# The next unit's two score tiles, their scaling and the side products take other places within a unit

## The chip, the core and the metric

The kernel runs on one core of a Trainium2 chip, in one launch. The metric is the device time of that launch in microseconds (us), lower being better. Beside the total, a profile of one execution is given: what each engine did and waited for. The engines are TensorE (PE in the rows; its weight loads are PEld), VectorE (DVE), ScalarE (ACT), GpSimd (POOL) and SyncE (SP), which issues the DMAs.

## What is computed

A four-layer encoder, one inference step, for 1024 prompt tokens and 32 sample tokens that have 512 cached positions. Layer i takes the mixer "ABCA"[i]:

```python
h = rmsnorm(x, norm_g[i]);  u = h @ w_in            # mixer columns, 4 memory queries, gate
A: softmax(q k^T / 8 + rel_bias, band of 8 chunks) v             # 12 heads
B: (softmax(q1 k1^T) - lam * softmax(q2 k2^T)) v, then rmsnorm   # 6 heads with two keys each
C: latent attention, k and v made from a latent, rotary part     # 12 heads
m = softmax(mq mk^T / 8) mv                                      # memory, 4 heads
x = x + (concat(mixer, m) * silu(gate)) @ w_out[i]
```

The matrices are float32. The kernel splits each operand into a high part (rounded to the matmul's type) and the low rest, and adds three products: high with high, high with low, low with high.

## The kernel before, in words

Each layer has 8 jobs of two heads (B: one head with two keys): two memory jobs (kind M), then six of the layer's kind. A job has five **units** (`units_of`): four of 256 prompt queries, in the order 0, 2, 1, 3 of the prompt for A, B and C, and at the end one of the 32 sample tokens. Below they are u0 to u4. A unit has two **tiles** of 128 queries (u4: one tile of 32) and n **chunks** of keys: A 2, 5, 4, 5, 1; B 1, 3, 2, 4, 1; C 2, 6, 4, 8, 1; M 2, 2, 2, 2, 1.

A unit goes through these steps:

- `scores` ("S", L1382): per tile, the scores of both lanes on TensorE. VectorE adds the bias and finds the row's limit (L1153), ScalarE takes the exponentials and their sums (L955). A tile of over 512 keys takes both PSUM banks of a lane, so the next tile's scores wait for its L1153.
- "N" (L1165 to L1177): VectorE scales the tile's probabilities by the inverse sums; for B it also subtracts the second lane (L1169 to L1173).
- `turn` (L1394): per chunk, TensorE transposes up to four blocks of probabilities into one of two PSUM banks; ScalarE copies the high part (L964), VectorE makes the low part (L1183). A turn waits for the low part of the turn before the last one. The unit's first turn waits for N of both its tiles.
- `times_v` ("pv", L1424): probabilities times values for a chunk, as soon as its low part is made; "evac" (L1207, B: L1202) multiplies the result into the gate.

Beside these run the products for the next job, called **side products** (`part`, L1361): q, k, v in three pieces each (C: uqe, uqo, ck, cv, 15 pieces), each of 24 matmuls (C: 9 or 6) into one PSUM bank that ScalarE reads out (L874). `BESIDE` deals them to the five units: 2, 2, 2, 2, 1 (C: 3, 4, 4, 3, 1; a memory job next: 1, 1, 1, 0, 0). When a weight has served its last piece, the weight two further on is split: ScalarE writes `w_hi` (L914), GpSimd `w_lo` (L1227). The values are turned as well (`v_turn`, L1406, L973, L1191); cached values are cast by "vconv" (L1140); "conv" (L1135, L1245) splits the next job's q and k; "bsum" and "bmul" (L1434, L985, L988, L1214) are B's norm; "rot" (L1020 to L1023) is C's rotation.

Every engine runs its own instructions strictly in the order of one list, `Plan.order`, which `Plan.unit` writes. So a step that stands earlier in the list is ahead of all later ones on each engine that has a share in it, and every such engine must get through it before what follows. In a unit of n chunks the list before has, per chunk c: turn(c), then of chunk 0 the last pv of the unit before, its evac and the scores of the next unit's tile 0; then the pieces of side products; then pv(c-1). The scores of the next unit's tile 1 stand at chunk 2 (n of 4 or more) or at chunk 1 (n of 2 or 3). N of tile 0 stands at chunk 2 (n of 4 or more) or at the unit's end, N of tile 1 always at its end. With two side products and five chunks, the first is cut over chunks 0 and 1, the second over chunks 2, 3 and 4.

Of the kernel before, what the change touches and what calls it, by code (L numbers as in the profile page):

```python
# [194 lines left out]
class Plan:  # L195
# [158 lines left out]
            order.append(("bmul", last))  # L354

    def unit(self, u, prev, nxt, sides, jobs):
        order = self.order
        job, n = u.job, len(u.chunks)
        at = job.units.index(u)
        following = next((j for j in jobs if j.n == job.n + 1), None)  # L360
        parts = [[] for _ in range(n)]
        for i, s in enumerate(sides):
            own = list(range(n))[n * i // len(sides):n * (i + 1) // len(sides)] or [n * i // len(sides)]
            for p, c in enumerate(own):
                parts[c].append((s, p, len(own)))
        second = 2 if n >= 4 else min(1, n - 1)
        two = nxt is not None and len(nxt.tiles) == 2
        turns = [] if job is jobs[0] else list(range(len(V_TURNS[job.kind])))
        after_b = prev is not None and prev.job.kind == "B"
        if at == 4 and following is not None:  # L370
            order.append(("bprep", following))
        for c in range(n):
            self.turn(u, c)
            if c == 0 and prev is not None:
                self.times_v(prev, len(prev.chunks) - 1)
                order.append(("evac", prev))
            if at == 0 and c == 0:
                if turns:
                    self.v_turn(job, 0)
                if following is not None:  # L380
                    order.append(("kload", following))
            if c == 0 and nxt is not None:
                self.scores(nxt, 0)
            if at == 3 and following is not None:
                if c == 0:
                    order.append(("bload", following))
                else:
                    if c <= 2:
                        order.append(("conv", following, c - 1))
            if two and c == second:  # L390
                if second >= 2:
                    order.append(("N", nxt, 0))
                if n == 1:
                    self.scores(nxt, 1)
            for x in parts[c]:
                self.part(*x)
            if two and c == second and n > 1:
                self.scores(nxt, 1)
            if after_b and c == 0:
                self.sum_of_squares(prev)  # L400
            if c > 0:
                self.times_v(u, c - 1)
            if after_b and c == min(1, n - 1):
                order.append(("bmul", prev))
            if at == 0 and len(turns) > 1 and c == min(1, n - 1):
                self.v_turn(job, 1)
            if at == 1 and c < len(turns) - 2:
                self.v_turn(job, c + 2)
            if at == 1 and c == 0 and job is not jobs[0] and job.kind in "AB":
                order.append(("vconv", job))  # L410
            if at == 1 and c == n - 1 and following is not None:
                order.append(("vload", following))
            if nxt is not None and not two and c == min(1, n - 1):
                order.append(("N", nxt, 0))
        if at == 3 and following is not None and n == 2:
            order.append(("conv", following, 1))
        if two:
            if second < 2:
                order.append(("N", nxt, 0))
            order.append(("N", nxt, 1))  # L420


def course():
# [1138 lines left out]
```

How the kernel before makes its waits and increments, by code:

```python
    def sync_program(sp):  # L717
# [1 line left out]
                         (lam[:, :], lambda_in.partition_broadcast(128))):  # L719
            sp.dma_start(dst, src).then_inc(consts_loaded.mark("consts", by=16), 16)
        sp.dma_start(mem_x, mem_in).then_inc(mem_loaded.mark("mem", by=16), 16)
        norm_key = None
        for item in plan.order:
            name = item[0]
            if name == "wload":
                n = item[1]
                source, index, kt, late = plan.weights[n]
                if late:
                    sp.wait_ge(*operand_lo.upto(plan.last_job[KINDS.index("C")].n, 1))
                if n >= 2:
                    sp.wait_ge(*wlo_made.upto(n - 2))
                src = dict(w8=w8, wc_q=wc_q, wc_kv=wc_kv)[source][index]
# [4 lines left out]
                _, ph, what, more = item  # L737
                if what == "norm":
                    norm_key = ph
                    for n, step in enumerate(norm_plan(more["what"], more.get("layer", 0))[3]):
                        if step[4] is not None:
                            sp.wait_ge(*normed.upto(ph, n))
                            sp.dma_start(step[4], raw[n % 2][:, 0:TOK]).then_inc(
                                normed_stored[n % 2].mark(ph, n, by=16), 16)
                elif what == "xsum":
                    sp.wait_ge(*normed.upto(norm_key, 31))
                    sp.dma_start(y_sb[:, 0:2, :], x_in[:, 0:2, :]).then_inc(x_head_loaded.mark("x", by=16), 16)
                elif what == "xsummed":
```

## Time and profile before

| | us |
|---|---|
| median of 3 runs (lowest to highest) | 3669.54 (3668.95 to 3675.02) |
| the profiled execution, its own time | 3669.48 |
| its span | 3667.6 |
| TensorE busy | 2939.5, 80% of the span |
| VectorE busy | 1550.0, 42% |
| ScalarE busy | 1227.0, 33% |
| GpSimd busy | 837.0, 23% |
| mean clock granted to TensorE | 0.877 of full |

The span is what the trace covers, 1.9 us less than the execution's own time. TensorE's two clock levels are 1.2 and 2.4 GHz; the granted clock of a stretch is the mean over it as a share of the higher level. A row of the timeline has the start, the duration, engine, line, operation and count; the bracket at its end is how long the engine had been idle before, and what released it. Line numbers are those of the kernel before; in the changed kernel all lines behind `Plan.unit` stand one lower.

### The profile page before, as it was taken

How to read it: one execution, taken by the hardware profiler on the slowest of the kernel's cores; microseconds unless marked ns; L12 is line 12 of the kernel's file. 1: busy time of each engine (PE TensorE's matmuls, PEld its weight loads, DVE VectorE, ACT ScalarE, POOL GpSimd, SP SyncE). 2: the span in 40 equal slices, each digit the busy share in tenths (PEclk: the TensorE clock that was granted, in tenths of full speed). 3: DMA queues.
4: the chain of work that ended last, by engine and by line, in shares of the span. 5: the costliest groups of instructions: out<-in, count | busy, mean ns of one | idle time of the engine just before them, and what ended most of it. 6: DMA issues, size and time to landing. Idle time of an engine off the chain costs nothing.

```text
span 3667.6 us, 46359 instructions
## 1 busy us (share of the span) xinstructions
PE 2939.5 (80%) x18786; PEld 2713.4 (74%) x18786; DVE 1550.0 (42%) x3502; ACT 1227.0 (33%) x2680; POOL 837.0 (23%) x434
## 2 busy tenths in 40 slices
PE   5888899979978777768887767776769888899977
PEld 4877888878967666657886756666659887888867
DVE  6124555542044444453205055555552214555552
ACT  3323444432233333333223233333332223344431
POOL 6412112204211111111420221211022412121212
PEclk8998999989989888878997977878779998999989
DMA  3211111122101111102210000000003111111111
GB/s 140 90 35 46 37 46 53 41 76 71 54 21 50 41 41 41 41 30 83 81 46 19 19 25 6 8 6 6 2 24 106 60 41 37 46 46 40 50 63 65
DMA packets 55892, 167.90 MB, mean 46 GB/s; under 512 B 6464, under 2 KB 14272, under 8 KB 55168
## 3 DMA queue, kind: packets, MB, share of 16 engines
q1 hardware_dynamic: 55680, 164.94, 13.3%
q8 instruction: 149, 2.44, 0.3%
q14 instruction: 63, 0.52, 0.0%
HBM read 131.13 MB, written 33.79 MB: 45 GB/s over the span
## 4 chain that ended last, share of the span: by engine, by line
PE 65%; DVE 17%; ACT 10%; issue 3%; POOL 3%; DMA 1%; SPq 0%; DVEq 0%; ACTq 0%
PE acc L1361 32%; PE scores L1382 8%; PE acc L1340 8%; PE acc L1424 7%; PE turned L1394 5%; ACT prob L955 5%; DVE prob L1176 3%; DVE prob L1153 3%; PE scores L1293 2%; POOL h_split L1235 2%; DVE pt_split L1183 2%; DVE prob L1177 2%; DVE raw L1041 2%; ACT pt_split L964 1%; POOL w_lo L1227 1%
## 5 line engine op out<-in xcount | busy, mean ns | idle before, releaser
L1361 PE MATMUL acc<-h_split,w_hi 128*128 128x352 f32 (+3 forms) x5116 | 1308.8, 339 | 98.8 <-POOL w_lo L1227 42.4
L1361 PEld LDWEIGHTS acc<-h_split,w_hi 128*128 128x128 f32 x5116 | 920.8, 199 | 137.6 <-POOL w_lo L1227 45.4
L1227 POOL TENSOR_TENSOR w_lo<-w_raw,w_hi 128x1024 fp32r<-128x1024 f32 (+2 forms) x172 | 392.5, 2285 | 2144.9 <-ACT w_hi L914 2144.8
L1361 PE MATMUL acc<-h_split,w_lo 128*128 128x352 f32 (+3 forms) x2558 | 846.1, 331 | 0.0
L1394 PE MATMUL turned<-ident,prob 128*128 128x128 f32 (+2 forms) x1866 | 318.2, 299 | 414.2 <-DVE prob L1177 286.5
L1183 DVE TENSOR_TENSOR pt_split<-turned,pt_split 128x512 fp32r<-128x512 f32 (+4 forms) x564 | 301.6, 552 | 687.4 <-ACT pt_split L964 686.7
L955 ACT ACTIVATE prob<-prob,stat 128x256 f32<-128x256 f32 (+9 forms) x576 | 386.5, 672 | 591.1 <-DVE stat L1153 591.1
L1394 PEld LDWEIGHTS turned<-ident,prob 128*128 128x128 f32 (+2 forms) x1866 | 232.8, 155 | 462.5 <-DVE prob L1177 313.0
L1424 PE MATMUL acc<-pt_split,v_split 128*64 128x256 f32 (+4 forms) x3486 | 496.6, 286 | 50.1 <-DVE pt_split L1183 49.1
L1361 PEld LDWEIGHTS acc<-h_split,w_lo 128*128 128x128 f32 x2558 | 506.2, 198 | 0.0
L1424 PEld LDWEIGHTS acc<-pt_split,v_split 128*64 128x64 f32 (+1 forms) x3486 | 417.1, 164 | 81.1 <-DVE pt_split L1183 57.0
L964 ACT ACTIVATE pt_split<-turned 128x512 fp32r<-128x512 f32 (+4 forms) x564 | 260.5, 482 | 550.8 <-PE turned L1394 547.8
L1153 DVE CUSTOM_DVE_ANT_0 prob<-scores,bias 128x256 f32<-128x256 f32 (+9 forms) x576 | 341.4, 633 | 237.9 <-PE scores L1382 234.6
L1382 PE MATMUL scores<-k_split,q_split 64*128 64x512 f32 (+10 forms) x2196 | 352.6, 392 | 48.0 <-issue 24.6
L1382 PEld LDWEIGHTS scores<-k_split,q_split 64*128 64x128 f32 (+3 forms) x2196 | 228.2, 213 | 121.3 <-issue 70.6
L1340 PE MATMUL acc<-h_split,w_hi 128*128 128x352 f32 x1152 | 280.1, 327 | 9.2 <-POOL w_lo L1227 9.2
L914 ACT ACTIVATE w_hi<-w_raw 128x1024 fp32r<-128x1024 f32 (+2 forms) x172 | 166.4, 971 | 299.1 <-PE acc L1340 219.7
L1340 PEld LDWEIGHTS acc<-h_split,w_hi 128*128 128x128 f32 x1152 | 203.3, 192 | 10.2 <-issue 10.2
L1135 DVE CAST q_split<-q_raw 128x256 fp32r<-128x256 f32 (+1 forms) x52 | 28.0, 539 | 385.3 <-ACT q_raw L874 385.3
L1340 PE MATMUL acc<-h_split,w_lo 128*128 128x352 f32 x576 | 187.2, 325 | 0.0
L1293 PE MATMUL scores<-h_split,w_hi 128*128 128x352 f32 x512 | 134.4, 347 | 51.1 <-POOL h_split L1235 38.5
L1176 DVE TENSOR_SCALAR prob<-prob,stat 128x256 f32<-128x256 f32 (+9 forms) x234 | 144.5, 617 | 8.3
(102 smaller groups left out, 2703.1 us busy)
## 6 DMA issues: line engine op xcount, KB each, us to landing
w_raw<-w SPq DMA_DIRECT2D x148, 512.0 KB, 3.5
x_scr<-y_sb SPq DMA_DIRECT2D x24, 528.0 KB, 5.2
y_sb<-x_scr SPq DMA_DIRECT2D x24, 528.0 KB, 5.4
bias<-rel_in SPq DMA_DIRECT2D x24, 320.0 KB, 3.4
raw<-kcache SPq DMA_DIRECT2D x18, 256.0 KB, 3.7
v_cache<-vcache SPq DMA_DIRECT2D x18, 256.0 KB, 3.7
y_sb<-x_in SPq DMA_DIRECT2D x8, 528.0 KB, 5.4
y_out<-raw SPq DMA_DIRECT2D x8, 528.0 KB, 2.7
```

Source lines behind the costliest of these rows:

```text
L955: act.activation(p, p, ACT.Exp, scale=-1.0, bias=stat[0:tile.rows, i:i + 1], accum_out=stat[0:tile.rows, 8 + i:9 + i]).then_inc(exps_ready ...
L964: ins = act.activation(pt[0:rows, chunk.p % 2, 0, c0:c0 + n], t_ps[chunk.a % 2][0:rows, c0:c0 + n], ACT.Copy)
L1153: dve.tensor_tensor_reduce(out=prob[0:tile.rows, at:at + tile.width], in0=s_ps[lane][0:tile.rows, tile.at:tile.at + tile.width], in1=bias[ ...
L1176: dve.tensor_scalar(p[0], p[0], inverse[0], None, ALU.mult)
L1183: ins = dve.tensor_tensor(pt[0:rows, chunk.p % 2, 1, c0:c0 + n], t_ps[chunk.a % 2][0:rows, c0:c0 + n], pt[0:rows, chunk.p % 2, 0, c0:c0 + ...
L1227: pool.tensor_tensor(w_lo[:, n % 2, 0:wide], w_raw[:, n % 2, 0:wide], w_hi[:, n % 2, 0:wide].bitcast(F32), ALU.subtract).then_inc(wlo_made ...
L1293: ins = pe.matmul(pair_banks[3 * i + c][:, 0:n], (w_hi, w_lo)[ws][:, w % 2, 128 * k:128 * k + 128], x[:, xs, k, a:a + n], start=k == 0 and ...
L1340: ins = pe.matmul(acc[i % 2][:, 0:n], (w_hi, w_lo)[ws][:, w % 2, 128 * k:128 * k + 128], h_v[:, xs, k, a:a + n], start=k == 0 and y == 0, ...
L1361: ins = pe.matmul(acc[s.bank][:, 0:s.cols], (w_hi, w_lo)[ws][:, w, 128 * k:128 * k + 128], x(xs, k), start=k == 0 and y == 0, stop=k == s. ...
L1382: ins = pe.matmul(s_ps[lane][0:tile.rows, tile.at + col:tile.at + col + n], q[rows, qs, tile.q0:tile.q0 + tile.rows], k[rows, ks, key:key ...
L1394: ins = pe.transpose(t_ps[chunk.a % 2][0:n, to:to + rows], prob[0:rows, at:at + n], ident[0:rows, 0:rows])
L1424: ins = pe.matmul(acc[0][0:width, dst:dst + w], v_sp[0:n, vs, block, 64 * lane:64 * lane + width], pt[0:n, chunk.p % 2, ps, src:src + w], ...
```

## The change

The steps are the same; only `Plan.unit` is rewritten, and with it the order of the list. In chunk 0 it now writes: turn(0), the last pv and the evac of the unit before, the scores of the next unit's tile 0, the value turn, the first side product, the scores of tile 1, the other side products of that chunk. From chunk 1 on: turn(c), then N of tile 0 (at chunk 1, n over 2), pv(c-1), N of tile 1 (at chunk 2), conv, and only then side products. Units of one and two chunks still have both N at their end. A side product is issued whole, in chunk n*i//len(sides). B's sum of squares stands one chunk later and its last multiplication later still.

```diff
--- before.py
+++ after.py
@@ -354,16 +354,14 @@
             order.append(("bmul", last))
 
     def unit(self, u, prev, nxt, sides, jobs):
+
         order = self.order
         job, n = u.job, len(u.chunks)
         at = job.units.index(u)
         following = next((j for j in jobs if j.n == job.n + 1), None)
         parts = [[] for _ in range(n)]
         for i, s in enumerate(sides):
-            own = list(range(n))[n * i // len(sides):n * (i + 1) // len(sides)] or [n * i // len(sides)]
-            for p, c in enumerate(own):
-                parts[c].append((s, p, len(own)))
-        second = 2 if n >= 4 else min(1, n - 1)
+            parts[n * i // len(sides)].append((s, 0, 1))
         two = nxt is not None and len(nxt.tiles) == 2
         turns = [] if job is jobs[0] else list(range(len(V_TURNS[job.kind])))
         after_b = prev is not None and prev.job.kind == "B"
@@ -371,53 +369,54 @@
             order.append(("bprep", following))
         for c in range(n):
             self.turn(u, c)
-            if c == 0 and prev is not None:
-                self.times_v(prev, len(prev.chunks) - 1)
-                order.append(("evac", prev))
-            if at == 0 and c == 0:
-                if turns:
+            if c == 0:
+                if prev is not None:
+                    self.times_v(prev, len(prev.chunks) - 1)
+                    order.append(("evac", prev))
+                if nxt is not None:
+                    self.scores(nxt, 0)
+                if at == 0 and turns:
                     self.v_turn(job, 0)
-                if following is not None:
+                if at == 0 and following is not None:
                     order.append(("kload", following))
-            if c == 0 and nxt is not None:
-                self.scores(nxt, 0)
-            if at == 3 and following is not None:
-                if c == 0:
+                if at == 3 and following is not None:
                     order.append(("bload", following))
-                else:
-                    if c <= 2:
-                        order.append(("conv", following, c - 1))
-            if two and c == second:
-                if second >= 2:
+                if parts[0]:
+                    self.part(*parts[0][0])
+                if two:
+                    self.scores(nxt, 1)
+                for x in parts[0][1:]:
+                    self.part(*x)
+                if n == 1 and nxt is not None:
+                    order += [("N", nxt, t) for t in range(len(nxt.tiles))]
+                if at == 1 and job is not jobs[0] and job.kind in "AB":
+                    order.append(("vconv", job))
+            else:
+                if c == 1 and n > 2 and nxt is not None:
                     order.append(("N", nxt, 0))
-                if n == 1:
-                    self.scores(nxt, 1)
-            for x in parts[c]:
-                self.part(*x)
-            if two and c == second and n > 1:
-                self.scores(nxt, 1)
-            if after_b and c == 0:
+                self.times_v(u, c - 1)
+                if c == 2 and two:
+                    order.append(("N", nxt, 1))
+                if at == 3 and following is not None and c in (1, 3 if n > 4 else 2):
+                    order.append(("conv", following, 0 if c == 1 else 1))
+                for x in parts[c]:
+                    self.part(*x)
+            if after_b and c == min(1, n - 1):
                 self.sum_of_squares(prev)
-            if c > 0:
-                self.times_v(u, c - 1)
-            if after_b and c == min(1, n - 1):
+            if after_b and c == min(3, n - 1) and n != 2:
                 order.append(("bmul", prev))
             if at == 0 and len(turns) > 1 and c == min(1, n - 1):
                 self.v_turn(job, 1)
             if at == 1 and c < len(turns) - 2:
                 self.v_turn(job, c + 2)
-            if at == 1 and c == 0 and job is not jobs[0] and job.kind in "AB":
-                order.append(("vconv", job))
             if at == 1 and c == n - 1 and following is not None:
                 order.append(("vload", following))
-            if nxt is not None and not two and c == min(1, n - 1):
-                order.append(("N", nxt, 0))
+        if n == 2 and nxt is not None:
+            order += [("N", nxt, t) for t in range(len(nxt.tiles))]
+        if n == 2 and after_b:
+            order.append(("bmul", prev))
         if at == 3 and following is not None and n == 2:
             order.append(("conv", following, 1))
-        if two:
-            if second < 2:
-                order.append(("N", nxt, 0))
-            order.append(("N", nxt, 1))
 
 
 def course():
```

What the engines now find in their order, at three places. (`pt_split` is the high and low part of turned probabilities, `turned0` and `turned1` the two banks of the turns, `acc1` the bank of the side products, `prob` the scores and probabilities, `raw0` and `raw1` v and k, `b_rstd` B's norm.)

ScalarE, an A job, unit u2 (4 chunks; the next unit's tiles are 640 keys wide). Before:

```order
L964 ACTIVATE pt_split_68<-turned0 128x512 [waits pv_done,turned]
L955 ACTIVATE prob_62,stat_75<-prob_62,stat_75 128x640 [waits scores_biased] x2
L964 ACTIVATE pt_split_68<-turned1 128x512 [waits pv_done,turned]
L874 ACTIVATE raw1_60<-acc1 128x352 [waits side_ready]
L964 ACTIVATE pt_split_68<-turned0 128x512 [waits pv_done,turned]
L955 ACTIVATE prob_62,stat_75<-prob_62,stat_75 128x640 [waits scores_biased] x2
L964 ACTIVATE pt_split_68<-turned1 128x128 [waits pv_done,turned]
```

Now:

```order
L963 ACTIVATE pt_split_68<-turned0 128x512 [waits pv_done,turned]
L954 ACTIVATE prob_62,stat_75<-prob_62,stat_75 128x640 [waits scores_biased] x2
L873 ACTIVATE raw1_60<-acc1 128x352 [waits side_ready]
L954 ACTIVATE prob_62,stat_75<-prob_62,stat_75 128x640 [waits scores_biased] x2
L963 ACTIVATE pt_split_68<-turned1 128x512 [waits pv_done,turned]
L963 ACTIVATE pt_split_68<-turned0 128x512 [waits pv_done,turned]
L873 ACTIVATE raw1_60<-acc1 128x352 [waits side_ready]
L913 ACTIVATE w_hi_52<-w_raw_51 128x1024 [waits w_loaded1]
L963 ACTIVATE pt_split_68<-turned1 128x128 [waits pv_done,turned]
```

Both pairs of exponentials now stand ahead of the copy of the turn of chunk 1, and the last side product's read and the weight's high part ahead of the copy of chunk 3.

ScalarE, the same job's last unit u4, with the first unit of the next job to prepare (tiles of 128 and 256 keys). Before:

```order
L955 ACTIVATE prob_62,stat_75<-prob_62,stat_75 128x128 [waits scores_biased] x2
L955 ACTIVATE prob_62,stat_75<-prob_62,stat_75 128x256 [waits scores_biased] x2
L874 ACTIVATE raw0_59<-acc1 128x352 [waits side_ready]
L914 ACTIVATE w_hi_52<-w_raw_51 128x1024 [waits w_loaded0]
L964 ACTIVATE pt_split_68<-turned0 128x512 [waits pv_done,turned]
```

Now:

```order
L954 ACTIVATE prob_62,stat_75<-prob_62,stat_75 128x128 [waits scores_biased] x2
L873 ACTIVATE raw0_59<-acc1 128x352 [waits side_ready]
L913 ACTIVATE w_hi_52<-w_raw_51 128x1024 [waits w_loaded0]
L954 ACTIVATE prob_62,stat_75<-prob_62,stat_75 128x256 [waits scores_biased] x2
L963 ACTIVATE pt_split_68<-turned0 128x512 [waits pv_done,turned]
```

The second tile's exponentials now stand behind the read of the side product and the high part of a weight.

VectorE, a B job, unit u0 (1 chunk; the next unit's tiles are 640 and 768 keys wide), from B's last multiplication on. Before:

```order
L1214 TENSOR_TENSOR y_sb_50<-y_sb_50,b_rstd_66 128x32 [waits b_rooted,o_read]
L1191 TENSOR_TENSOR v_split_56<-turned0,v_split_56 128x512 [waits turned_hi]
L1165 RECIPROCAL stat_75<-stat_75 128x2 [waits exps_ready]
L1169 TENSOR_SCALAR stat_75<-stat_75,small_76 128x1 [waits recips_ready]
L1171 TENSOR_SCALAR prob_62<-prob_62,stat_75 128x640
L1173 SCALAR_TENSOR_TENSOR prob_62<-prob_62,stat_75 128x640 [waits lam_recips]
L1165 RECIPROCAL stat_75<-stat_75 128x2 [waits exps_ready]
L1169 TENSOR_SCALAR stat_75<-stat_75,small_76 128x1 [waits recips_ready]
L1171 TENSOR_SCALAR prob_62<-prob_62,stat_75 128x768
L1173 SCALAR_TENSOR_TENSOR prob_62<-prob_62,stat_75 128x768 [waits lam_recips]
L1183 TENSOR_TENSOR pt_split_68<-turned1,pt_split_68 128x512 [waits turned_hi]
```

Now:

```order
L1164 RECIPROCAL stat_75<-stat_75 128x2 [waits exps_ready]
L1168 TENSOR_SCALAR stat_75<-stat_75,small_76 128x1 [waits recips_ready]
L1170 TENSOR_SCALAR prob_62<-prob_62,stat_75 128x640
L1172 SCALAR_TENSOR_TENSOR prob_62<-prob_62,stat_75 128x640 [waits lam_recips]
L1164 RECIPROCAL stat_75<-stat_75 128x2 [waits exps_ready]
L1168 TENSOR_SCALAR stat_75<-stat_75,small_76 128x1 [waits recips_ready]
L1170 TENSOR_SCALAR prob_62<-prob_62,stat_75 128x768
L1172 SCALAR_TENSOR_TENSOR prob_62<-prob_62,stat_75 128x768 [waits lam_recips]
L1213 TENSOR_TENSOR y_sb_50<-y_sb_50,b_rstd_66 128x32 [waits b_rooted,o_read]
L1190 TENSOR_TENSOR v_split_56<-turned0,v_split_56 128x512 [waits turned_hi]
L1182 TENSOR_TENSOR pt_split_68<-turned1,pt_split_68 128x512 [waits turned_hi]
```

In a unit of one chunk the scaling of both tiles now stands ahead of the norm's multiplication and of the low part of the turned values.

## Rows read from the trace of the kernel before

**Rows 1.** Waits of TensorE: who waited for whom, us in total, times, longest.

```profile
PE turned L1394 <- DVE prob L1177: 286.5, 95, 8.2
PE turned L1394 <- DVE prob L1173: 117.7, 24, 7.5
PE acc L1424 <- DVE pt_split L1183: 49.1, 28, 4.8
```

**Rows 2.** One job each (A, B, C, M, M): length, PE/PEld/DVE/ACT/POOL busy (instructions), clock, DMA, GB/s.

```profile
655.79:730.78 74.99, 68.27 (x520) 63.34 (x518) 39.54 (x104) 30.46 (x71) 15.46 (x9) 0.95 0.13 45
1424.15:1519.77 95.62, 72.24 (x437) 64.81 (x436) 45.46 (x108) 33.99 (x82) 15.87 (x8) 0.82 0.11 39
2260.56:2365.78 105.22, 75.54 (x441) 67.18 (x442) 58.11 (x117) 37.02 (x89) 19.29 (x12) 0.79 0.03 7
1037.88:1072.72 34.84, 24.03 (x161) 20.77 (x162) 22.46 (x68) 13.04 (x38) 6.63 (x4) 0.83 0.08 23
1072.72:1140.20 67.48, 59.27 (x375) 53.22 (x376) 29.88 (x93) 21.72 (x60) 13.53 (x7) 0.91 0.12 43
```

**Rows 3.** Timeline, an A job's u0 to u1: start, duration, engine, [idle before it <- releaser].

```profile
667.81 0.60 PE L1406 MATMUL turned<-ident,raw 128*128 128x128 f32 x4
669.68 0.57 ACT L973 ACTIVATE v_split<-turned 128x512 fp32r<-128x512 f32 x1
670.28 0.69 DVE L1191 TENSOR_TENSOR v_split<-turned,v_split 128x512 fp32r<-128x512 f32 x1 [1.54 <-ACT v_split L973]
673.28 0.48 PE L1394 MATMUL turned<-ident,prob 128*128 128x128 f32 x1 [4.87 <-DVE prob L1177]
```

**Rows 4.** Timeline, a layer's last A job, which has no side products, u1 and u2.

```profile
751.75 0.71 ACT L955 ACTIVATE prob<-prob,stat 128x512 f32<-128x512 f32 x1
752.45 1.06 ACT L964 ACTIVATE pt_split<-turned 128x512 fp32r<-128x512 f32 x2
753.80 0.45 PE L1424 MATMUL acc<-pt_split,v_split 128*64 128x256 f32 x1 [2.32 <-DVE pt_split L1183]
776.06 0.92 PE L1424 MATMUL acc<-pt_split,v_split 128*64 128x256 f32 x6 [1.05 <-DVE pt_split L1183]
777.65 0.92 PE L1424 MATMUL acc<-pt_split,v_split 128*64 128x256 f32 x6 [0.24 <-DVE pt_split L1183]
```

**Rows 5.** Timeline, an M job's u2, where a weight is split beside the scaling.

```profile
1113.72 0.62 PE L1382 MATMUL scores<-k_split,q_split 64*128 64x256 f32 x6
1114.19 1.05 ACT L914 ACTIVATE w_hi<-w_raw 128x1024 fp32r<-128x1024 f32 x1
1115.28 2.53 DVE L1176 TENSOR_SCALAR prob<-prob,stat 128x256 f32<-128x256 f32 x1
1115.32 2.35 POOL L1227 TENSOR_TENSOR w_lo<-w_raw,w_hi 128x1024 fp32r<-128x1024 f32 x1 [15.95 <-ACT w_hi L914]
1117.73 0.34 DVE L1177 TENSOR_SCALAR prob<-prob,stat 128x256 f32<-128x256 f32 x1
1118.85 0.93 PE L1394 MATMUL turned<-ident,prob 128*128 128x128 f32 x4 [3.66 <-DVE prob L1177]
```

**Rows 6.** Timeline, a B job's u0.

```profile
1428.73 0.80 PE L1382 MATMUL scores<-k_split,q_split 64*128 64x512 f32 x2 [1.79 <-DVE stat L1153]
1431.06 0.96 DVE L1153 CUSTOM_DVE_ANT_0 prob<-scores,bias 128x768 f32<-128x768 f32 x1 [2.39 <-PE scores L1382]
1440.73 0.63 PE L1406 MATMUL turned<-ident,raw 128*128 128x128 f32 x4
1442.82 0.16 DVE L1165 RECIPROCAL stat<-stat 128x2 f32<-128x2 f32 x1
1446.57 0.69 PE L1394 MATMUL turned<-ident,prob 128*128 128x128 f32 x2 [5.20 <-DVE prob L1173]
```

**Rows 7.** Timeline, a C job's u1: the rotation's start and the next unit's first turn.

```profile
2302.16 1.25 DVE L1020 TENSOR_TENSOR raw<-w_rest,rope_sb 32x1056 f32<-32x1056 f32 x1
2307.57 0.69 PE L1394 MATMUL turned<-ident,prob 128*128 128x128 f32 x2 [5.17 <-DVE prob L1177]
```

**Rows 8.** The stretches behind two of these waits, columns as in rows 2.

```profile
673.20:679.30 6.10, 6.02 (x28) 5.47 (x29) 2.50 (x8) 1.90 (x5) 0.00 (x0) 0.54 0.00 0
1118.80:1126.30 7.50, 7.45 (x43) 6.68 (x44) 2.29 (x7) 1.69 (x5) 0.00 (x0) 0.77 0.38 137
```

## The prediction

> **What bounds the kernel now.** I read first who waits for whom on TensorE, since it is busy 80% of the span. Its largest wait is one place: the first turn of a unit waits for VectorE's scaling, 286.5 + 117.7 = 404 us; waits of pv for the low part of a turn are 49 us [rows 1]. The change goes for the first and touches what keeps the second small. Then one job of each kind, length less TensorE's busy time [rows 2]: A 74.99 - 68.27 = 6.7 us idle, B 23.4, C 29.7, a first memory job (from u0's evac on) 10.8, a second one 8.2. So an A job has little to win, a B or C job much. Last the timeline at single waits [rows 3 to 7], to see which instruction of which engine ends each.
>
> An A job now has one large wait, 4.87 us at the turn into u1 [rows 3]: the scores of tile 1 (S1 from here on) come late, their exponentials hold up the copy of the turned values (it starts 669.68, the turn ended 668.41), the low part follows at 670.28, and both scalings stand behind that. Its other units lose 1.5 us together, because the pieces of side products lie over all chunks: each covers the 2 us from a turn to its low part.
>
> **The change, part by part.** No work is added or removed: all of it is order. I go through one job of each kind and ask per unit what TensorE waits for next. A whole side product of A, B or M takes 3.9 to 4.2 us of TensorE (between 1431.0 and 1440.73 lie two, with 0.6 us of idle and a 0.3 us sum [rows 6]). I cost its being whole at nothing: same matmuls, same bank.
>
> *A, u0* (two chunks). S1 goes ahead of the second side product, which now covers its exponentials. But both N stay at the end of the list, behind the low part of the values turned after that product. From the start of that copy to the turn is 673.28 - 669.68 = 3.6 us [rows 3], and only the 1.2 us by which the copy was late is saved. New wait: 3.75 us, for 4.87 here and 5.3 in the unit with small waits.
>
> *A, u2* (four chunks). On ScalarE the exponentials of S1 now stand ahead of the copy of chunk 1, and no side product stands between turn 1 and its pv: TensorE has only turn 1, pv 0, turn 2, some 1.6 us. The same meeting exists now in the job without side products: the exponential ends at 752.45, the copy starts there, and pv has waited 2.32 us [rows 4]. I take 2.3. At chunk 3 the read of a side product (0.47) and the high part of a weight (1.05 [rows 5]) stand ahead of the copy: 1.1 us more. Sum 3.4, for 1.0 now.
>
> *A, u1* (five chunks). The same, with a weight's split in it: GpSimd's w_lo would end some 3.95 us after S1 starts (1117.67 - 1113.72 [rows 5]), and VectorE's cast of the cached values stands in its way as the scaling does there. Behind that cast come the low part of the value turn (0.3, an estimate: a quarter of the columns of rows 3), for which turn 2 waits, and that of chunk 1. TensorE has work until about 2.4. New wait 2.6, and 0.2 for a bare chunk later on (the last of [rows 4]): 2.8, for 0.5 now.
>
> *A, u3*: bare chunks at 0.24 [rows 4] and conv ahead of the last low part: 1.3, for 0.
>
> *A, u4* (one chunk). S1 moves behind the only side product, so nothing covers its chain, and by that product the next weight is split. This is just what an M job's u2 shows [rows 5]: S1 at 1113.72, the high part of the weight ahead of the exponentials, the first scaling 2.53 us long because w_lo runs beside it, the turn at 1118.85: 5.1 us from S1's start, of which TensorE has 0.6 (there 1.5, hence 3.66). New wait 4.5, for 0 now.
>
> Here the row and a rule differ. In the rows the scaling started 0.04 us before w_lo and still took 2.53 us, for 0.34 of the next alike [rows 5]; so I price VectorE as the one that loses. The Trainium skill, page "SBUF — State Buffer", section "Who interferes with whom", says that the operation of VectorE and GpSimd that issues first holds the port that they share, and the other blocks for its whole length; by this, with VectorE first, the wait in u4 would be 4.5 - 2.2 = 2.3. The sum goes by the row.
>
> A job: 3.75 + 2.8 + 3.4 + 1.3 + 4.5 = 15.75, less 6.7: +9.0 us. Ten A jobs have a successor: +90. The two last ones have no side products and meet the same waits as now: 0. Bounds per job: if none of the new waits came but u0's gain stayed, -1.5; if each bare chunk cost 1.05 (the other row of that kind [rows 4]), 8 such chunks add 6.4: +15.
>
> *B*, now 23.4 a job. u0 has 1.8 us before S1 and 5.2 at the turn [rows 6], 0.6 more at a side product. The side product now covers the first. The scaling no longer stands behind the norm and the value turn: from S1's end its biases take 1.9, both scalings 3.7 (1442.82 to 1446.5), in all 5.75, and TensorE has a side product, the sum and the value turn, 4.65. New wait 1.1 for 7.6. u4: as in A with B's longer scaling, 5.0 for 5.8. u1: the second scaling is still behind the last low part, 2.8 for 3.7. u2: both scalings still at the end, with w_lo beside one, 5.1 for 6.3. u3: 0.8 for 0. Sum 14.8: -8.6, times 5 jobs -43, and -2 for the last: -45. Between 0 (the scaling waits elsewhere) and -15 a job.
>
> *C*, now 29.7. In u0 and u1 the scaling waits behind the rotation, 5.4 us from its start to the turn [rows 7]. In u0 it stays there; in u1 both N go ahead of it, but then the last pv waits, whose low part is behind the rotation. u2 gains some 3 us, since its scaling is early, u3 and u4 lose 1 or so each. I take -2 a job, -10 in all; between -6 and +4 a job.
>
> *M*. The first memory job's side product moves ahead of S1, so scaling has less cover, and its low part is behind the exponentials: 1.7 us more in u0 and u1 each, 4 jobs: +15. The second one's two products stand on both sides of S1: its three waits go (-7.4), u4's 4.5 comes: -3, 3 jobs, -9; in layer C it has none: +4. Sum +10.
>
> *The clock.* After the 4.87 us wait TensorE was granted 0.54 over 6.1 us, after the 3.66 us wait 0.77 over 7.5 us [rows 8]: below the 2.4 GHz level in part of it, 2.8 and 1.7 us lost if all of it is bound by the clock. An A job gets two waits of about 4 us and two of 2 for one of 4.9; I take +2 us a job, between 0 and +5: +20. B loses one long wait: -5.
>
> Sum: +90 - 45 - 10 + 10 + 20 - 5 = **+60 us** on the profiled execution's 3669.48, which agrees with the median of 3669.54 to 0.06: **3730 us**. DMA: the side products end earlier, so the loads of weights and the stores of k and v are issued earlier, never later by more than a chunk; TensorE waits for none of them in these jobs. I cost this at 0.
>
> **The rivals.** *VectorE keeps the port* (0.12): the scaling in u4 isn't held up. 18 such places (10 A, 5 B, 3 from M), 2.4 us each: 3730 - 43 = 3687. For it stands the start 0.04 us earlier, and the rule above is this one; against it the 2.53 us.
>
> *The copies are not late* (0.11), the one on the faster side. Place: ScalarE between S1 and the pv of chunk 1, in A's u1 and u2 above all. If the exponentials are through before TensorE wants that pv, 2.8 + 3.4 a job fall away, 62 us in all, and 20 of the clock: 3730 - 82 = 3648, the 404 us wait being shortened and nothing put in its place. For it: the wait named first is nine-tenths of the two [rows 1]. Against: 2.32 us in rows 4. It decides at about 5 us per A job, clock included: below that B and C, 50 us with their clock and M, win.
>
> *Bare chunks cost more* (0.10): 1.05 instead of 0.24 [rows 4], 8 in each of 10 A jobs, 6.4 us each: 3730 + 64 = 3794.
>
> *It does not do what it says* (0.04): in units of one and two chunks N stays last, so if these set the pace nothing but the place of S1 changes: 3670.
>
> **How the numbers follow.** The forecast has 0.63. 0.2% (7.3 us) is about what a measurement here can tell from no change. Faster by more: 0.11, the second rival. Within: 0.05, the last and a sliver. Slower: 0.84. The range takes in the first rival, A's terms at half to one and a half (45 us either way) and C's bounds: 3680 to 3785.
>
> **What would show it.** Right: TensorE's wait for the low part (49 us now) rises by 60 to 100 us, most of it in A jobs, and the wait for scaling falls by less than half; an A job is near 86 us for 75, a B job near 86 for 95.6; the copy of chunk 1 in A's u2 starts as the second exponential ends. The forecast is wrong if A jobs stay under 78 us, if the scaling in u4 is not stretched by w_lo, or if a B job doesn't get shorter.

## The result, and the profile after

The changed kernel takes 3714.97 us (median of 4 runs, 3714.07 to 3716.97) and the kernel before 3669.24 in the runs beside it: 1.0129 times as long, 95% interval 1.0105 to 1.0153, or **+45.7 us**. The page of the changed kernel, its span, busy times and granted clock:

```profile
span 3713.2 us, 46359 instructions
...
PE 2985.9 (80%) x18786; PEld 2763.2 (74%) x18786; DVE 1578.9 (43%) x3502; ACT 1219.6 (33%) x2680; POOL 833.3 (22%) x434
...
PEclk8988989988998898979987887787789979999979
```

The same 18786 matmuls are busy 46.4 us longer (2939.5 before), and the mean granted clock is 0.873 for 0.877. TensorE's idle time, span less busy time, is the same in sum (728.1 us before, 727.3 now): the whole difference is busy time of the same matmuls. These sums hide opposite movements. Who waits on TensorE, changed kernel (us in total, times, longest), answering [rows 1]:

```profile
PE turned L1393 <- DVE prob L1176: 240.0, 64, 7.5
PE acc L1423 <- DVE pt_split L1182: 132.2, 113, 3.9
PE turned L1393 <- DVE prob L1172: 84.5, 24, 6.3
...
PE turned L1393 <- DVE v_split L1190: 24.4, 12, 2.2
```

The wait for scaling falls from 404 to 324.5 us, the wait for a low part rises from 49 to 132 (28 times to 113), and a turn now waits for the low part of a value turn, 24 us. Against the 80 us saved stand 107 us of new waits. What closes the balance are smaller ones: the waits of a side product for ScalarE's reads before it fall from 36 us to 10, and B's wait for its norm, 9 us, goes.

By kind, all mixer jobs of one layer, columns as in [rows 2]. The kernel before, layers A, B, C:

```profile
357.95:784.50 426.55, 375.67 (x2858) 345.07 (x2856) 229.98 (x598) 172.30 (x404) 79.98 (x42) 0.94 0.12 41
1140.20:1681.13 540.93, 396.06 (x2373) 351.74 (x2370) 262.53 (x620) 193.85 (x468) 82.11 (x42) 0.82 0.10 36
2260.56:2760.54 499.98, 360.18 (x2073) 318.80 (x2073) 272.20 (x557) 174.03 (x413) 80.03 (x48) 0.78 0.03 9
```

The changed kernel, the same stretches:

```profile
356.34:853.91 497.57, 411.18 (x2870) 375.54 (x2870) 241.45 (x598) 171.96 (x405) 77.29 (x41) 0.89 0.10 34
1206.75:1678.05 471.30, 381.31 (x2377) 339.69 (x2378) 279.41 (x620) 191.91 (x468) 80.74 (x41) 0.87 0.11 40
2263.49:2738.41 474.92, 351.19 (x2073) 313.41 (x2073) 270.64 (x557) 173.57 (x413) 79.01 (x48) 0.81 0.03 9
```

A loses 71.0 us here and 67.2 in its second layer (425.91 to 493.09), B gains 69.6, C gains 25.1; all else, the memory jobs among it, makes the rest, +2. In A, idle time (length less TensorE's busy time) grows by 35.5 us in the layer shown, and busy time by another 35.5 at 0.89 of the clock for 0.94: half of A's loss is the clock.

One job each (A, B, C, M, M), changed kernel, answering [rows 2]:

```profile
622.37:711.06 88.69, 74.25 (x519) 68.39 (x521) 41.79 (x103) 30.23 (x71) 15.20 (x8) 0.90 0.12 38
1373.14:1455.72 82.58, 68.68 (x437) 61.81 (x437) 48.64 (x107) 33.60 (x82) 15.98 (x8) 0.89 0.13 46
2263.49:2365.59 102.10, 75.30 (x441) 68.01 (x442) 58.61 (x118) 36.91 (x89) 19.26 (x12) 0.80 0.02 7
1109.25:1147.70 38.45, 26.64 (x168) 23.08 (x170) 20.20 (x67) 12.81 (x38) 6.64 (x4) 0.77 0.07 22
1147.70:1206.75 59.05, 54.10 (x371) 50.73 (x373) 28.50 (x92) 21.11 (x59) 14.98 (x7) 0.93 0.18 63
```

The waits of this A job are now 3.66, 2.44, 3.17, 0.80 and 4.37 us in u0 to u4. Timeline of its u2, changed kernel, beside [rows 4]:

```profile
671.47 0.81 ACT L954 ACTIVATE prob<-prob,stat 128x640 f32<-128x640 f32 x1
672.28 1.06 ACT L963 ACTIVATE pt_split<-turned 128x512 fp32r<-128x512 f32 x2
673.63 0.45 PE L1423 MATMUL acc<-pt_split,v_split 128*64 128x256 f32 x2 [2.17 <-DVE pt_split L1182]
...
678.79 1.05 ACT L913 ACTIVATE w_hi<-w_raw 128x1024 fp32r<-128x1024 f32 x1
680.76 0.46 PE L1423 MATMUL acc<-pt_split,v_split 128*64 128x128 f32 x4 [1.00 <-DVE pt_split L1182]
```

The copy starts as the exponential ends, at 672.28; at chunk 3 the high part of a weight stands ahead of the copy. In its u1 the long wait ends otherwise, with the low part of a value turn on VectorE, which stands behind a cast of the cached values:

```profile
649.84 2.37 POOL L1226 TENSOR_TENSOR w_lo<-w_raw,w_hi 128x1024 fp32r<-128x1024 f32 x1 [32.69 <-ACT w_hi L913]
650.48 2.01 DVE L1139 CAST v_split<-v_cache 128x512 fp32r<-128x512 f32 x1
652.41 0.27 DVE L1190 TENSOR_TENSOR v_split<-turned,v_split 32x128 fp32r<-32x128 f32 x1
652.73 1.11 PE L1393 MATMUL turned<-ident,prob 128*128 128x128 f32 x4 [2.17 <-DVE v_split L1190]
```

The cast starts while w_lo runs and takes 2.01 us; where no w_lo is beside it (run e8 below) it takes 0.42. The job's u4, beside [rows 5]:

```profile
701.92 0.62 PE L1381 MATMUL scores<-k_split,q_split 64*128 64x256 f32 x6
702.39 1.05 ACT L913 ACTIVATE w_hi<-w_raw 128x1024 fp32r<-128x1024 f32 x1
703.47 2.47 DVE L1175 TENSOR_SCALAR prob<-prob,stat 128x128 f32<-128x128 f32 x1
703.51 2.35 POOL L1226 TENSOR_TENSOR w_lo<-w_raw,w_hi 128x1024 fp32r<-128x1024 f32 x1 [2.93 <-ACT w_hi L913]
...
706.91 0.81 PE L1393 MATMUL turned<-ident,prob 128*128 128x128 f32 x4 [4.37 <-DVE prob L1176]
```

A scaling of 128 columns takes 2.47 us beside the w_lo that started 0.04 us behind it. And u0 to u1, beside [rows 3]:

```profile
723.95 0.60 PE L1405 MATMUL turned<-ident,raw 128*128 128x128 f32 x4
724.59 0.60 ACT L972 ACTIVATE v_split<-turned 128x512 fp32r<-128x512 f32 x1
725.22 0.69 DVE L1190 TENSOR_TENSOR v_split<-turned,v_split 128x512 fp32r<-128x512 f32 x1 [2.51 <-ACT v_split L972]
728.21 1.12 PE L1393 MATMUL turned<-ident,prob 128*128 128x128 f32 x4 [3.66 <-DVE prob L1176]
```

The copy of the values starts at once (their turn ended at 724.55), but both scalings still stand behind it, and 3.62 us pass from copy to turn. Behind such waits the clock is low; the stretches behind the waits of u4 and u0, changed kernel, columns as in [rows 2]:

```profile
706.90:713.76 6.86, 6.85 (x50) 6.37 (x51) 1.59 (x4) 0.60 (x1) 0.00 (x0) 0.53 0.35 114
728.20:736.74 8.54, 8.53 (x41) 7.76 (x41) 2.48 (x7) 1.91 (x5) 0.00 (x0) 0.63 0.01 2
```

### The profile page after: what moved, and what is told of

Its sections match the earlier page's. It is cut to its first block, busy times and chain, and to the rows that moved or that the text cites. A ratio compares the mean times of both kernels' runs of the same rounds, so it can differ in the third digit from the quotient of the medians.

```text
span 3713.2 us, 46359 instructions
## 1 busy us (share of the span) xinstructions
PE 2985.9 (80%) x18786; PEld 2763.2 (74%) x18786; DVE 1578.9 (43%) x3502; ACT 1219.6 (33%) x2680; POOL 833.3 (22%) x434
## 3 DMA queue, kind: packets, MB, share of 16 engines
q8 instruction: 149, 2.44, 0.3%
## 4 chain that ended last, share of the span: by engine, by line
PE 65%; DVE 19%; ACT 8%; issue 4%; POOL 3%; DMA 1%; SPq 0%; DVEq 0%; ACTq 0%
PE acc L1360 32%; PE scores L1381 9%; PE acc L1423 8%; PE acc L1339 8%; PE turned L1393 4%; DVE prob L1152 3%; DVE pt_split L1182 3%; ACT prob L954 3%; DVE prob L1175 2%; PE scores L1292 2%; ACT pt_split L963 2%; POOL h_split L1234 2%; DVE raw L1040 2%; DVE prob L1176 1%; POOL w_lo L1226 1%
## 5 line engine op out<-in xcount | busy, mean ns | idle before, releaser
L1360 PEld LDWEIGHTS acc<-h_split,w_hi 128*128 128x128 f32 x5116 | 938.9, 202 | 92.2 <-POOL w_lo L1226 44.6
L1423 PE MATMUL acc<-pt_split,v_split 128*64 128x256 f32 (+4 forms) x3486 | 534.2, 297 | 134.6 <-DVE pt_split L1182 132.2
L1423 PEld LDWEIGHTS acc<-pt_split,v_split 128*64 128x64 f32 (+1 forms) x3486 | 432.3, 173 | 167.0 <-DVE pt_split L1182 161.7
L1339 PEld LDWEIGHTS acc<-h_split,w_hi 128*128 128x128 f32 x1152 | 203.3, 192 | 10.2 <-issue 10.2
L873 ACT ACTIVATE raw<-acc 128x352 f32<-128x352 f32 (+1 forms) x132 | 61.9, 469 | 329.8 <-PE acc L1360 329.7
```

Of the source, the lines that this page charges most:

```text
L1339: ins = pe.matmul(acc[i % 2][:, 0:n], (w_hi, w_lo)[ws][:, w % 2, 128 * k:128 * k + 128], h_v[:, xs, k, a:a + n], start=k == 0 and y == 0, ...
L1360: ins = pe.matmul(acc[s.bank][:, 0:s.cols], (w_hi, w_lo)[ws][:, w, 128 * k:128 * k + 128], x(xs, k), start=k == 0 and y == 0, stop=k == s. ...
L1423: ins = pe.matmul(acc[0][0:width, dst:dst + w], v_sp[0:n, vs, block, 64 * lane:64 * lane + width], pt[0:n, chunk.p % 2, ps, src:src + w], ...
```

## The experiments

My theory: the early scores pay wherever TensorE waited for scaling; what they cost comes from ScalarE and VectorE being handed the new steps ahead of the copy that the running unit wants, with no piece of a side product to cover it, and from the clock behind each wait. Rivals: the whole issue is free and the early scores cost; the wait in u4 is the chain of scores, exponentials and scaling alone, and not w_lo beside the scaling; the clock costs little.

**The two halves of the change apart.** Run e1_cut is the changed kernel with side products cut over the chunks again; run e4_whole_only is the kernel before with side products whole.

```diff
 for i, s in enumerate(sides):
-    parts[n * i // len(sides)].append((s, 0, 1))
+    own = list(range(n))[n * i // len(sides):n * (i + 1) // len(sides)] or [n * i // len(sides)]
+    for p, c in enumerate(own):
+        parts[c].append((s, p, len(own)))
```

(e4 has the reverse of this edit, in the kernel before.)

> The changed kernel with one part undone: side products are cut over the chunks again; scores and scaling stay where the change puts them. Theory (order, unit by unit): the pieces cover the late copies again. In an A job the waits of pv in u1, u2 and u3 (2.4 + 3.2 + 0.8 us after the change) fall to under 1.5 together, u0 (3.7) and u4 (4.4) stay; an A job falls from 88.6 to about 82 us, the total from 3715 to about 3640 (3620 to 3665), below the kernel before. Rival (the place of the second scores alone decides, cutting does nothing): 3715, within 10.

> The kernel before with one part of the change alone: side products issued whole, every score and scaling where it was. Theory: chunks without a product leave copies uncovered and the second scaling, still last, has less before it: an A job's u1 and u2 lose some 1.5 and 2 us more, u0 and u4 nothing: 75 to about 80 us, the total 3669 to about 3720 (3690 to 3745). Rival (whole or cut is all the same, only the scores' place costs): 3669, within 10.

Measured: e1 3558.68 us, 0.9704 times the kernel before [0.9686, 0.9723]; e4 3770.9, 1.0271 [1.0244, 1.0299]. TensorE's waits in e1:

```profile
PE turned L1395 <- DVE prob L1178: 222.6, 65, 7.5
...
PE acc L1425 <- DVE pt_split L1184: 65.8, 47, 4.3
...
PE turned L1395 <- DVE prob L1174: 74.5, 24, 6.4
```

and in e4:

```profile
PE turned L1392 <- DVE prob L1175: 308.9, 97, 8.2
...
PE turned L1392 <- DVE prob L1171: 127.2, 24, 7.5
...
PE acc L1422 <- DVE pt_split L1181: 70.6, 58, 5.2
```

The early order alone is worth -110 us with cut products (-56 with whole ones), the whole issue alone +102 (+156 in the new order). So the change is a gain and a larger loss, and the two are not independent: the loss is 54 us larger with the early order. In e1 the A job's waits are 3.66, 0, 0.27, 0, 4.37: half or a third of a side product between a turn and its pv covers both the exponentials and the copy, and in u1 the weight is split later (w_lo starts 3 us after the cast's low part); so u1, u2 and u3 lose next to nothing, and the wait for low parts halves. Both results lie outside the expected ranges: e1 gains more, e4 loses more.

**The wait in u4, and the clock.** Run e2_u4_first puts both score tiles of a one-chunk unit ahead of its only side product; run e7_fill leaves the order and fills the wait with 24 useless matmuls into the side products' bank, where nobody reads them (in layers A and B).

```diff
+                early = two and n == 1 and len(parts[0]) == 1
+                if early:
+                    self.scores(nxt, 1)
                 if parts[0]:
                     self.part(*parts[0][0])
-                if two:
+                if two and not early:
                     self.scores(nxt, 1)
```

> The changed kernel with one part undone: in the one-chunk unit u4 both score tiles of the next unit go ahead of its only side product again. Theory: that product covers biases, exponentials and both scalings; the waits at the turn behind u4 (4.4 us in A and after M, 4.3 in B, 2.9 in C) go in A and M, fall below 1 in B, to 2 in C; with the low clock behind each, about 6 us in each of 18 places: 3715 - 110 = 3605 (3590 to 3640). Rival (those waits are only moved, since the next unit has its own late scaling): 3700 or more.

```diff
+                if n == 1 and two and len(parts[0]) == 1 and job.layer != 2:
+                    order.append(("fill", parts[0][0][0], 24))
...
+                for y in range(count):
+                    pe.matmul(acc[s.bank][:, 0:352], h_v[:, 0, 0, 0:128], h_v[:, 0, y % KT, 0:352], start=True, stop=True)
```

> The changed kernel with 24 more matmuls, of no use, in u4 between the second scores and the turn that waits 4.4 us there, in the bank of the side product just read; only in the layers A, B, A. Nothing else changes; they last 3.7 us, so the turn is no later. Theory (a wait of TensorE costs its own length and again some 3 us, because the granted clock falls behind it): with work that fills the wait the clock stays at the higher level, 18 places, 2.5 to 3.5 us each: 3715 - 55 = 3660 (3650 to 3680). Rival (the time beyond the waits has another cause, such as transfers or GpSimd): 3715 or more.

Measured: e2 3571.42 us, 0.9737 [0.9723, 0.9752]; e7 3656.22, 0.9971 [0.9961, 0.9982]; e7 is inside its expected range, e2 gains 19 us more than its range allows. An A job of e2, columns as in [rows 2]:

```profile
527.04:607.40 80.36, 70.26 (x519) 64.93 (x519) 40.01 (x104) 30.11 (x71) 15.21 (x8) 0.95 0.13 42
```

and of e7:

```profile
541.18:626.54 85.36, 74.89 (x543) 68.96 (x543) 41.84 (x104) 30.30 (x71) 15.21 (x8) 0.94 0.12 40
```

In e2 the wait in u4 is gone, and the job is 8.3 us shorter, not 4.4: idle 14.4 to 10.1, busy 74.25 to 70.26. In e7 VectorE and ScalarE are as late as in the changed kernel; TensorE has 24 matmuls more, waits 0.36 us in u4 in place of 4.37, and the job is still 3.3 us shorter, at a clock of 0.94 for 0.90. Over 18 such places that is 59 us, as much as the whole difference (3714.97 - 3656.22 = 58.75). So a wait of 4 us in u4 costs 3.3 to 4 us more behind it; e7 shows that this is the clock, since there nothing else comes earlier.

**w_lo beside the scaling.** Two ways to keep w_lo from running beside the scaling of u4: e3_split_later puts the weight's split (w_hi, w_lo and the next load) behind both scalings in the list; e9_lo_held leaves w_hi in place and has GpSimd's w_lo alone wait for the scalings (`lo_after` lists the weights that are split in such a unit).

```diff
+                held = n == 1 and len(parts[0]) == 1
...
+                if held:
+                    while order[-1][0] in ("wsplit", "wload"):
+                        moved.insert(0, order.pop())
...
                     order += [("N", nxt, t) for t in range(len(nxt.tiles))]
+                order += moved
```

> The changed kernel, but in u4 the weight that is split by the last side product is split behind the two scalings in the list, so neither its high part on ScalarE nor its low part on GpSimd is beside them. Theory (VectorE's first scaling loses 2.1 us to GpSimd's low part): the wait at the turn behind u4 falls from 4.4 to about 2.3; with less low clock about 3 us in 18 places: 3660 (3640 to 3685). Rival (GpSimd is harmless; it is the chain scores, bias, exponential, scaling alone): the wait stays at 3.5 or more, 3700 or above.

```diff
                 pool.wait_ge(*whi_made.upto(n))
+                if n in plan.lo_after:
+                    pool.wait_ge(*probs_ready.upto(plan.lo_after[n].n))
```

> The changed kernel, but in u4 GpSimd makes the low part of the weight only when both scalings are done; its high part on ScalarE stays where it is, ahead of the second exponentials. Theory (GpSimd holds up VectorE's first scaling by 2.1 us): the scaling of 128 columns falls from 2.47 to about 0.28 us, the second tile's then waits only for its exponentials, and the turn's wait falls from 4.4 to 2.8, near the 2.5 of the kernel that moved the whole split: 3670 to 3695. Rival (the high part on ScalarE is what was gained by moving the split): the wait stays at 4 or more, 3705 or above.

Measured: e3 3664.61 us, 0.9986 [0.9977, 0.9995]; e9 3663.23, 0.9981 [0.997, 0.9991]. Timeline of an A job's u4 in e9:

```profile
604.02 1.05 ACT L918 ACTIVATE w_hi<-w_raw 128x1024 fp32r<-128x1024 f32 x1
...
605.11 0.29 DVE L1180 TENSOR_SCALAR prob<-prob,stat 128x128 f32<-128x128 f32 x1
...
606.95 0.44 PE L1400 MATMUL turned<-ident,prob 128*128 128x128 f32 x2 [2.77 <-DVE prob L1181]
607.04 2.36 POOL L1233 TENSOR_TENSOR w_lo<-w_raw,w_hi 128x1024 fp32r<-128x1024 f32 x1 [4.77 <-DVE prob L1181]
```

With w_lo behind it the same scaling takes 0.29 us for 2.47 and the wait 2.77 for 4.37 (2.50 in e3). The two runs end 1.4 us apart: taking w_hi off ScalarE's way as well, which e3 does, bought nothing more in the total. e3 lies in its expected range, e9 7 us below it. So w_lo beside the scaling costs 50 us here, clock included (18 places in layers A and B, four smaller ones in C). The rest of u4's wait is the chain of scores, exponentials and scaling; with that chain ahead of the side product, in e2, the wait is gone.

**The exponentials ahead of the copy.** Run e8_scores_behind_turn puts the second scores behind the turn of chunk 1 in units of over two chunks, with whole products as in the changed kernel.

```diff
-                if two:
+                if two and n <= 2:
                     self.scores(nxt, 1)
...
             else:
+                if c == 1 and n > 2 and two:
+                    self.scores(nxt, 1)
```

> The changed kernel, but in units of three chunks or more the second scores stand behind the turn of chunk 1 instead of ahead of it, so on ScalarE the copy of chunk 1 goes ahead of their exponentials. Theory (that copy is late behind the exponentials): in A's u1 and u2 the waits of 2.2 us go, since the side product of chunk 2 covers the next copy; 1.0 at chunk 3 of u2 stays: an A job from 88.6 to about 83 us, the total about 3660 (3640 to 3685). Rival (the bare chunks are too short whatever stands first): 3700 or more.

Measured: 3643.68 us, 0.9934 [0.9917, 0.995], 71 us below the changed kernel. An A job of e8:

```profile
540.84:623.18 82.34, 72.08 (x519) 66.47 (x519) 40.77 (x104) 30.27 (x71) 15.17 (x8) 0.91 0.13 41
```

Its waits are 3.66, 0.28, 1.00, 0.81, 4.38: the 2.4 and 3.2 us of u1 and u2 shrink to 0.3 and 1.0 (what is left in u2 is w_hi at chunk 3), and the job is 6.4 us shorter for 4.3 us of waits. In u2 the order of two entries on ScalarE is what the wait was. In u1 the run removes two causes at once: the cast of the cached values now stands ahead of the second scores' biases, starts 4.85 us before w_lo and takes 0.42 us. What each of the two was worth there no run shows.

**The repairs together.** Run e5_cut_u4 has e1 and e2; run e6_scale_first has both scalings of a two-chunk unit ahead of the second value turn as well.

> Both undoings together: side products cut over the chunks, and in u4 both score tiles ahead of the only side product; the early scores and scaling in the other units stay. Theory: the waits that each removed are different ones (pv in u1 to u3; the turn behind u4), so the gains add: 3559 less the 144 us between 3715 and 3571, about 3415 (3400 to 3460). Rival (both removed the same wait, or the next late step takes its place): 3540 or more.

```diff
+            if n == 2 and c == 1 and nxt is not None:
+                order += [("N", nxt, t) for t in range(len(nxt.tiles))]
             if at == 0 and len(turns) > 1 and c == min(1, n - 1):
                 self.v_turn(job, 1)
...
-        if n == 2 and nxt is not None:
-            order += [("N", nxt, t) for t in range(len(nxt.tiles))]
```

> As the last, and in units of two chunks both scalings stand ahead of the second value turn in the list instead of at the unit's end. Theory (the wait at the turn behind A's u0, 3.66 us, is that the scalings stand behind the low part of the value turn on VectorE): it falls to 1.0 or less, with the low clock behind it 5 us in each of 10 A jobs and a little in C: about 55 us below the last. Rival (the chain scores, bias, exponential, scaling sets that wait): within 15 of the last.

Measured: e5 3407.59 us, 0.9288 [0.9274, 0.9302]; e6 **3357.5 us, 0.9153 [0.9135, 0.917]**, the fastest of all. The gains of e1 and e2 add (e5 is 151 us below e1, e2 was 144 below the changed kernel), so they removed different waits. An A job of e6:

```profile
487.33:553.54 66.21, 65.51 (x518) 61.29 (x518) 38.83 (x105) 30.21 (x71) 15.28 (x8) 1.00 0.15 51
```

TensorE is idle 0.7 us of it, at the full clock; the wait in u0 fell from 3.66 to 0.42. Its 65.51 us of busy time is what an A job costs at the upper level: the changed kernel's 74.25 hold 8.7 us of low clock, the kernel before's 68.27 hold 2.8.

## Why the prediction was right, and where it was off

The sign and the mechanism held: forecast 3730 us, measured 3714.97, inside the range and 15 us below.

- **The waits of an A job**, step by step. u0: 3.75 forecast, 3.66 measured; that N stays behind the value turn is shown by e6. u1: 2.8 and 2.44, of which 2.17 end with the low part behind the held cast, as forecast. u2: 3.4 and 3.17; that exponentials ahead of the copy make 2.17 of it is shown by e8, and the 1.00 left is w_hi. u3: 1.3 and 0.80. u4: 4.5 and 4.37. Together 15.75 and 14.44; taking the pattern of each from a place of the kernel before where the same meeting happened [rows 4, 5] was worth it.
- **The clock was the mis-sized term.** "I take +2 us a job, between 0 and +5": the A job's busy time rose by 6.0 us (68.27 to 74.25), above the upper bound. I had read 2.8 us lost behind a 4.87 us wait and 1.7 behind one of 3.66 [rows 8] and took two waits of about 4 us and two of 2 us, less the 4.87, for +2. Measured, one 4.37 us wait costs 3.3 (e7) to 4.0 us (e2), and an A job has two such waits and two of 2 to 3 us. With 110 us forecast for A, clock included, it lost 138.
- **B and C** gain for the reason given, but more: B 70 us for 50, C 25 for 10. Again half of the error is clock: in the B layer busy time fell by 14.8 us, where the forecast has 5; in C by 9.0, where it has none. The idle times of a B job were near, unit by unit as well: u0 1.1 forecast and 0.94 measured, u1 2.8 and 2.57, u2 5.1 and 5.56, u3 0.8 and 0.52, u4 5.0 and 4.31, in all 14.8 and 13.9. These waits are read from the trace; no run parts the causes in B and C. A lost 28 us more than forecast, B and C gained 35 more: that these cancel is luck, and it is why the total is nearer than its terms.
- **The memory jobs.** The first one is 3.6 us longer, where +15 over four of them was forecast; but its waits grew by 1.0 us and not by 3.4, and 2.6 are busy time, so this term was met by luck. The second one is 8.4 shorter, where 3 were forecast: its waits went and came as forecast (8.2 us before, 4.95 now, all in u4), and the rest is again the clock.
- **"I cost its being whole at nothing"** is true of the matmuls alone. Through the gaps that it uncovers it costs 102 us in the old order and 156 in the new (e4, e1). Its own price of 3.9 to 4.2 us is right at the higher level; the two products of [rows 6] from which it is taken last 8.8 us together, 4.4 each, partly at the lower one. The terms of u1, u2 and u3 held its price in A; that it is larger than the whole result, so that the other half of the change by itself gains 110 us, stands nowhere in the prediction, and e1, forecast far too high, showed it.
- **The rivals.** *VectorE keeps the port* fell: the scaling took 2.47 us. Its price was near: 43 us forecast for its absence, 50 and 52 measured by e3 and e9, clock and the places in C included. By the rule of the Trainium skill (page "SBUF — State Buffer", section "Who interferes with whom") a VectorE operation that uses two ports shares a pair with GpSimd, and whichever issues first holds it for its whole length. The forecast took all 18 places for alike; the traces show two kinds. In the six of layer B w_lo starts first, so there the rule itself has the scaling held, and it is, for 2.33 us:

```profile
1282.00 2.34 POOL L1226 TENSOR_TENSOR w_lo<-w_raw,w_hi 128x1024 fp32r<-128x1024 f32 x1 [4.67 <-ACT w_hi L913]
1282.10 2.33 DVE L1170 TENSOR_SCALAR prob<-prob,stat 128x128 f32<-128x128 f32 x1
```

The twelve of the A layers go against it as long as the recorded start is taken for the issue: there the scaling is 0.03 to 0.04 us ahead, and held all the same. In layer C the lead is larger; VectorE and GpSimd in a u4 there, changed kernel, and at another place of C in the kernel before:

```profile
2561.31 0.29 DVE L1175 TENSOR_SCALAR prob<-prob,stat 128x128 f32<-128x128 f32 x1
2561.42 1.03 POOL L1226 TENSOR_TENSOR w_lo<-w_raw,w_hi 128x384 fp32r<-128x384 f32 x1 [6.52 <-ACT w_hi L913]
2561.51 1.02 DVE L1176 TENSOR_SCALAR prob<-prob,stat 128x128 f32<-128x128 f32 x1
...
2224.58 0.75 DVE L1177 TENSOR_SCALAR prob<-prob,stat 128x1024 f32<-128x1024 f32 x1
2224.64 1.53 POOL L1227 TENSOR_TENSOR w_lo<-w_raw,w_hi 128x384 fp32r<-128x384 f32 x1 [26.28 <-ACT w_hi L914]
```

With 0.11 us the first scaling goes through in 0.29 us, and the second, which starts behind w_lo, is held for 1.02. With 0.06 us the scaling takes 0.75, as long as the one before it without w_lo, and w_lo takes 1.53 for 1.03. So the rule fits all these places if a lead of 0.04 us in the record is no lead at the port; what orders the two within that time no run here shows.
- *The copies are not late* fell by the timeline of u2 above. *Bare chunks cost more* fell: u3, with its five chunks, lost 0.80 us in all. *It does not do what it says* fell with B's and C's shorter jobs.

## What to carry to other kernels

In a kernel whose engines follow one list, the work that fills gaps should be cut and dealt over all of them: 4 us of it in one place leaves every other gap open, here at 156 us. Before a step is moved forward, look at what it now stands ahead of on each engine it uses: preparing the next unit early gained where its exponentials did not go ahead of a copy that the running unit was waiting for, or where a piece of a side product covered that copy, and where the weight's split did not fall on the scaling. And count a wait of 4 us on TensorE at nearly twice its length, as long as the work behind it is bound by the clock.

## What the runs showed of the hardware that was not expected

Useless matmuls made the kernel faster: 24 of them in each of 18 waits of 4 us took 59 us off, since the products behind ran at a higher granted clock (0.94 for 0.90 over an A job). And a scaling that the trace shows starting 0.04 us ahead of GpSimd's subtraction is held for the subtraction's whole 2.35 us, while a lead of 0.06 us was enough, at another place, for the scaling to go through at its own length and for the subtraction to be held, 1.53 us for 1.03.
